# Experts: four groups of two gathers in place of the first two groups of four

## The chip, the cores and the metric

The kernel runs on one core of a Trainium2 chip. The metric is the device time of one execution in microseconds (us), median of several runs; lower is better.

## The reference

Two transformer blocks over 512 tokens of width 1024, all in float32. The first block is a mixer (attention beside a gated linear recurrence), then the expert layer, then a gated projection. The second block has two layers, each with a mixer and a feed-forward part. The change touches the expert layer only:

```
q = (ht @ w_q).reshape(T, 8, 2, 128)
s = einsum('thpc,hpnc->thpn', q, sub_keys)      # scores of 128 keys, twice a head
v1, i1 = top_k(s[:, :, 0], 16);  v2, i2 = top_k(s[:, :, 1], 16)
cand = v1[..., :, None] + v2[..., None, :]      # 256 candidates
top_s, pos = top_k(cand, 16)                    # 16 experts of 16384 a head and token
g = softmax(top_s)
a = einsum('thkd,td->thk', u[idx], ht)          # row of u with the token
out = einsum('thk,thkd->td', gelu(a) * g, v[idx])
```

## The kernel before, in words

The stage is `peer` (L1168). Its tokens are cut into 32 units of 128 partitions: a partition is one token of 32 (`TOK`) and one head of four, so a unit is 32 tokens with four heads. Four units (`QUAD`), called j = 0 to 3, are one of eight supers (`SUPERS`): a tile t of 128 tokens with one half of the heads. For each unit there are 16 experts s a partition, and each (super, j, s) is one gather: POOL's indirect DMA (L1296) brings to each of the 128 partitions one row of `peer_uv`, 2048 floats, the row of u and the row of v side by side, 1 MB in all. There are 8 x 4 x 16 = 512 gathers.

A gather lands in one of the slots of `pair` (nine at first, `EARLY`; a tenth, `pair_last`, is added when the projections no longer need its place). Then, group by group of mostly four gathers:

- DVE takes the dot product of each u row with the token's row (L1742) into `a`;
- ACT takes gelu of the group's few values (L1583);
- DVE multiplies by the softmax weight into `wt` (L1750);
- ACT makes one 128x32 matrix `diag` a gather from `spread` scaled with `wt` (L1588);
- PE multiplies `diag` with the v row, two halves of 512 columns (L1471), and adds it into `po`. Unit j writes the 32 rows `po[j * TOK:(j + 1) * TOK]`. The last matmul of the group raises `used`.

POOL issues the gathers in the order of the groups, and one that reuses a slot waits until the group that last read this slot is used:

```
elif before is not None:
    pool.wait_ge(used, before + 1)
```

Nothing else frees a slot, and `used` counts whole groups.

Beside this runs what makes the experts' numbers. The query projections for tile 0 are done ahead (`project_first`, L1303); those of the other 384 columns come one by one as `project_rest(i)` (L1317), eight of them, and after them eight of 512 columns, `project(i)` (L1329). PE multiplies into `acc`, ACT copies out to `qT` (`take_rest`, L1508). `project_rest(i)` with i of 2 or more waits until ACT has taken number i - 2. `score(u)` gives a unit's scores, `tokens(n)` turns token rows, and DVE picks the 16 experts of a unit in four parts (`pick`): best keys, other keys, best candidates, names and weights. SP loads the projection weights for `project` in 1 MB chunks; the first of these loads waits for `made` of 2, which is the end of `project_rest(1)`.

The order of all this is written out by hand, in tables over the group number g. `sequence()` (L1109) lists which gathers are in which group, `pick_times()` (L1125) how many parts of picking DVE does behind which group (-1 is before the first), `slots()` (L1140) gives slots, and `rest_at`, `project_at`, `tokens_at` and the like (L1231 and after) say behind which group each other piece stands. Every engine walks the groups in order and puts these pieces between them. PE's last pieces before group 0 are `project_rest(0)`, `score(3)`, `project_rest(1)`, `project_rest(2)`; ACT's are `take_rest(0)`, `score(3)`, `take_rest(1)`.

Of the kernel before, what the change touches and what calls it, by code (L numbers as in the profile page):

```python
# [32 lines left out]
PH, PK, PN, PX = 8, 16, 128, 128 * 128  # L33
# [1068 lines left out]
SUPERS = [(0, 0), (1, 0), (0, 1), (1, 1), (2, 0), (2, 1), (3, 0), (3, 1)]  # L1102
QUAD, TOK = 4, 32
RING, EARLY = 10, 9
DONE = 3 * P
SOON = 14


def sequence():  # L1109


    first = [[(0, 0), (0, 1), (0, 2), (0, 3)], [(0, 4), (0, 5), (1, 0), (1, 1)], [(0, 6), (0, 7), (1, 2), (1, 3)],
             [(0, 8), (0, 9), (1, 4), (1, 5)]]
    first += [[(0, 10), (1, 6), (1, 7), (2, 0)], [(0, 11), (1, 8), (2, 1), (2, 2)]]
    first += [[(0, 12 + i), (1, 9 + i), (2, 3 + i), (3, i)] for i in range(4)]
    first += [[(1, 13 + i), (2, 7 + i), (3, 4 + 2 * i), (3, 5 + 2 * i)] for i in range(2)]
    first += [[(1, 15), (2, 9), (2, 10), (3, 8)], [(2, 11), (2, 12), (3, 9), (3, 10)], [(2, 13), (2, 14), (3, 11), (3, 12)],
              [(2, 15), (3, 13), (3, 14), (3, 15)]]
    out = [[(0, j, s) for j, s in group] for group in first]
    for su in range(1, len(SUPERS)):  # L1120
        out += [[(su, j, s) for j in range(QUAD)] for s in range(PK)]
    return out[:-1] + [out[-1][0:2], out[-1][2:3], out[-1][3:4]]


def pick_times():  # L1125


    counts = {-1: 8, 0: 2, 1: 2, 2: 2, 3: 2, 4: 0, 15: 2}
    counts.update({5: 0, 6: 0})
    counts.update({7 + i: 2 for i in range(8)})  # L1130
    todo = [(u, part) for u in range(QUAD * len(SUPERS)) for part in range(4)]
    times, g = {}, -1
    while todo:
        n = counts.get(g, 1)
        times[g], todo = todo[:n], todo[n:]
        g += 1
    return times


def slots(groups):  # L1140


    queue, found, filled = [(s, None) for s in range(EARLY)], [], [0] * RING
    for g, group in enumerate(groups):
        if g == PK:
            queue = [(s, -1) for s in range(EARLY, RING)] + queue
        for _ in group:
            s, before = queue.pop(0)
            filled[s] += 1
            found.append((s, before, filled[s]))  # L1150
            queue.append((s, g))
    return found
# [15 lines left out]
def peer(core, following):  # L1168
# [6 lines left out]
    with Stage(core) as st:  # L1175
# [31 lines left out]
        plain = h_rows[:, 0, :, :].rearrange("p j d -> p (j d)")  # L1207
        hp = plain[:, 0:KT * DONE].rearrange("p (k s) -> p k s", k=KT)
        w_proj = core.hT[:, 0:4, :].rearrange("p k s -> p (k s)")
# [18 lines left out]
        ident = core.mats["ident"]  # L1228
        w = core.dram["w_peer"]

        late = 2 * PK * 3  # L1231
        project_at = {g: 8 + g - 5 for g in range(5, 13)}
        tokens_at = {start + n: 2 * QUAD * t + n for t, start in ((1, 7), (2, 3 * PK + 3), (3, 4 * PK + 3)) for n in range(2 * QUAD)}
        out_at = {3 * PK: 0, 4 * PK: 1, late: 2}
        back_at = {3 * PK + 2: 0, 4 * PK + 2: 1, late: 2}
        lift_at = {late - 8 + n: n for n in range(KT)}
        gate_at = {late + 4 + n: n for n in range(KT)}
        next_at = late + 4 + KT + 1
# [8 lines left out]
        def shut(n):  # L1247

            return plain[:, KT * DONE + n % 2 * DONE:KT * DONE + (n % 2 + 1) * DONE]

        rest_at = {g: (3 + g,) for g in range(5)}

        def scored_at(g):

            return [u for u in range(QUAD, units) if at_group[u, 0] == g + 2]
# [46 lines left out]
        def _(pe):  # L1302
# [14 lines left out]
            def project_rest(i):  # L1317
                if i < 2:
                    pe.wait_ge(first_taken, i + 1)
                else:  # L1320
                    pe.wait_ge(taken, i - 1)
                for k in range(KT):
                    if i == 0:
                        pe.wait_ge(normed, KT + k + 1)
                    last = pe.matmul(acc[:, i % 2, P:S], ring[i // 2][:, k * 256 + i % 2 * P:k * 256 + (i % 2 + 1) * P], core.hT[:, k, P:S],
                                     start=(k == 0), stop=(k == KT - 1))
                last.then_inc(made, 1)
# [53 lines left out]
            def sums_done():  # L1381

                pe.wait_ge(squared, 2)
                for k in range(KT):
                    last = pe.matmul(pt[:, 0:DONE], core.mats["ones"][:, :], hp[:, k, :], start=(k == 0), stop=(k == KT - 1))
                last.then_inc(summed, 1)
# [12 lines left out]
            def gate(n):  # L1399
# [7 lines left out]
                for k in range(KT):  # L1407
                    if n == 0:
                        pe.wait_ge(lift_normed, k + 1)
                    last = pe.matmul(acc[:, n % 2, 0:DONE], gate_ring[n // 2 % 2][:, k * 256 + n % 2 * P:k * 256 + (n % 2 + 1) * P], hp[:, k, :],  # L1410
                                     start=(k == 0), stop=(k == KT - 1))
                last.then_inc(gate_made, 1)

            def soon(n):
# [7 lines left out]
                for k in range(KT):  # L1422
                    if n == 0:
                        pe.wait_ge(soon_normed, k + 1)
                    last = pe.matmul(acc[:, n % 2, 0:DONE], soon_ring[n // 2 % 2][:, k * 256 + n % 2 * P:k * 256 + (n % 2 + 1) * P],
                                     core.hT[:, k, 0:DONE], start=(k == 0), stop=(k == KT - 1))
                last.then_inc(soon_made, 1)
# [28 lines left out]
            project_rest(0)  # L1456
            score(3)
            project_rest(1)
            project_rest(2)
            begun = set()  # L1460
            for g, group in enumerate(groups):
                for i, (su, j, s) in enumerate(group):
                    t = SUPERS[su][0]
# [3 lines left out]
                for half in range(2):  # L1467
                    for i, (su, j, s) in enumerate(group):
                        t, quad = SUPERS[su]
# [3 lines left out]
                                         start=((t, j, half) not in begun), stop=(quad == 1 and s == PK - 1), skip_group_check=True)  # L1473
# [29 lines left out]
        def _(act):  # L1503
# [4 lines left out]
            def take_rest(i):  # L1508
                act.wait_ge(made, i + 1)
                act.activation(qT[:, i, P:S], acc[:, i % 2, P:S], ACT.Copy).then_inc(taken, 1)  # L1510
# [5 lines left out]
            def score(u):  # L1516
                act.wait_ge(scored, u + 1)
                if u >= 2:
                    act.wait_ge(keyed, u - 1)
                act.activation(sc[:, u % 2, :, :], ps[:, :, :], ACT.Copy).then_inc(sc_ready, 1)  # L1520
# [6 lines left out]
            def exponentials(u):  # L1527
                act.wait_ge(summing, u + 1)
                act.activation(ex[:, :], ex[:, :], ACT.Exp, accum_out=tot[:, 0:1]).then_inc(expd, 1)
# [50 lines left out]
            for g, group in enumerate(groups):  # L1580
                size = len(group)
                act.wait_ge(dotted, starts[g] + size)
                act.activation(ge[:, g % 4, 0:size], a[:, g % 4, 0:size], ACT.Gelu_apprx_tanh).then_inc(gelu_done, 1)  # L1583
                act.wait_ge(wt_ready, g + 1)
                if g >= 3:
                    act.wait_ge(used, g - 2)
                for i in range(size):
                    act.activation(diag[:, g % 3, i, :], spread[:, :], ACT.Copy, scale=wt[:, g % 4, i:i + 1]).then_inc(diag_ready, 1)  # L1588
                for u in scored_at(g - 1):
                    score(u)  # L1590
                for u, part_ in times.get(g, []):
                    if part_ == 3:
                        exponentials(u)
                if g == 0:
                    take_rest(2)
                for i in rest_at.get(g - 1, ()):
                    take_rest(i)
                if g - 1 in project_at:
                    project(project_at[g - 1])
                if g - 1 in tokens_at:  # L1600
                    tokens(tokens_at[g - 1])
                if g in out_at:
                    out(out_at[g], g)
                if g == late + 1:
                    act.wait_ge(added, 6)
                    squares(squared)
                if g == late + 3:
                    act.preload_act_table_set(LN_EXP)
                    act.wait_ge(summed, 1)
                    inverse_root(act, core.rstd[:, 0:DONE], pt[:, 0:DONE], D, core.eps[:, 0:1], logged, 0).then_inc(rooted, 1)  # L1610
                if g - 1 in gate_at:
                    gate(gate_at[g - 1])
                if g - 1 in lift_at:
                    lift(lift_at[g - 1])
                if g == next_at:
                    act.wait_ge(lifted, KT)
                    squares(next_squared)
                if g == next_at + 2:
                    act.preload_act_table_set(LN_EXP)
                    act.wait_ge(next_summed, 1)  # L1620
                    inverse_root(act, core.rstd[:, 0:DONE], pt[:, 0:DONE], D, core.eps[:, 0:1], logged, 1).then_inc(next_rooted, 1)
                if g == next_at + 3:
                    soon_shift()
                if g - 1 in soon_at:
                    soon(soon_at[g - 1])
# [1677 lines left out]
```

## Time and profile before

| | us |
|---|---|
| median of three runs | 3299.95 |
| the three runs | 3292.05, 3299.95, 3301.63 |
| the profiled execution, its own time | 3293.69 |
| its span | 3291.9 |
| PE busy in it | 2581.9 (78%) |
| DVE busy | 2048.9 (62%) |
| ACT busy | 736.8 (22%) |
| POOL busy | 649.0 (20%) |

Times in the trace are counted from the span's start. The profiled execution takes 1.8 us more than its span. The expert stage's gathers lie between 584 and 1930 us.

In the rows below an instruction's line stands behind its engine, then output and input tile. Behind `x` is how many instructions were merged. In brackets is the time for which the engine had stood idle and what ended that. PE's float32 matmuls show as two records each.

### The profile page before, as it was taken

What the parts mean: (1) busy time and instruction counts of PE and PEld (TensorE: products, weight loads), DVE (VectorE), ACT (ScalarE), POOL (GpSimd) and SP (SyncE); (2) the same over time, 40 slices, a digit from 0 to 9 for tenths busy, and PEclk for the clock granted to TensorE, in tenths of its full rate; (3) what the DMA queues carried; (4) which work ended last, traced back from release to release, by engine and by line L of the source; (5) the groups of instructions that cost most, each with busy time, mean ns of one, the idle gap of its engine ahead of it and who ended that gap; (6) DMA issues with size and microseconds to landing.
All of it is one profiled execution on the core that took longest, in us unless ns stands there. A gap on an engine that the chain in (4) does not pass through costs nothing. (4 is left out here: it accounts for less than half of the span.)

```text
span 3291.9 us, 34612 instructions
## 1 busy us (share of the span) xinstructions
PE 2581.9 (78%) x13120; PEld 1490.9 (45%) x13120; DVE 2048.9 (62%) x4464; ACT 736.8 (22%) x1676; POOL 649.0 (20%) x649
## 2 busy tenths in 40 slices
PE   9999899895333453434575779999999998999998
PEld 4554545441000121101132347458844476878887
DVE  6676831777777777677776439547487686465422
ACT  2144211222111222212343221122111232211000
POOL 1211000344444444444444310000000000000000
PEclk9999999997656666657787889999999999999999
DMA  6764212799999999999999983022255563122222
GB/s 213 259 238 159 77 64 90 305 420 409 421 421 419 416 417 417 419 416 419 416 418 415 420 340 124 26 80 77 90 192 214 204 224 124 64 88 80 89 90 77
DMA packets 120567, 810.93 MB, mean 246 GB/s; under 512 B 13936, under 2 KB 16496, under 8 KB 32464
## 3 DMA queue, kind: packets, MB, share of 16 engines
q0 software_dynamic: 91312, 619.09, 46.6%
q1 hardware_dynamic: 29088, 189.62, 15.5%
q8 instruction: 104, 1.70, 0.2%
q14 instruction: 63, 0.52, 0.0%
HBM read 779.30 MB, written 29.36 MB: 246 GB/s over the span
## 5 line engine op out<-in xcount | busy, mean ns | idle before, releaser
L1471 PE MATMUL po<-pair,diag 128*32 128x512 f32 x1868 | 432.6, 925 | 495.4 <-ACT diag L1588 495.0
L1742 DVE SCALAR_TENSOR_TENSOR pair<-pair,shared 128x1024 f32<-128x1024 f32 x467 | 566.7, 1225 | 327.4 <-DMA pair<-in_peer_uv,idx 315.1
L1296 POOL DMA_INDIRECT pair<-in_peer_uv,idx x467 | 529.1, 1133 | 859.7 <-PE po L1471 540.8
L1471 PEld LDWEIGHTS po<-pair,diag 128*32 128x32 f32 x1868 | 77.5, 145 | 731.7 <-ACT diag L1588 581.2
L1583 ACT ACTIVATE ge<-a 128x4 f32<-128x4 f32 (+1 forms) x130 | 26.7, 205 | 949.3 <-DVE pair L1742 929.4
L1471 PE MATMUL po<-shared,diag 128*32 128x512 f32 x180 | 144.9, 953 | 109.3 <-ACT diag L1588 109.3
L2175 PE MATMUL acc<-a,ring 128*128 128x512 f32 x512 | 220.9, 592 | 0.0
L2175 PEld LDWEIGHTS acc<-a,ring 128*128 128x128 f32 x512 | 97.3, 190 | 122.0 <-issue 122.0
L1862 DVE TENSOR_TENSOR weight_sums<-ring 128x512 f32<-128x512 f32 x53 | 36.7, 692 | 167.5 <-DMA ring<-in_w_fc 151.3
L1886 PE MATMUL bank<-hT,ring 128*128 128x256 f32 x592 | 139.9, 379 | 0.0
L1886 PE MATMUL bank<-hT,weight_sums 128*128 128x256 f32 x592 | 139.8, 379 | 0.0
L520 PE MATMUL acc<-hT,first 128*128 128x512 f32 x304 | 133.8, 594 | 0.0
L1588 ACT ACTIVATE diag<-spread,wt 128x32 f32<-128x32 f32 x512 | 122.7, 309 | 31.8 <-DVE wt L1750 31.2
L520 PE MATMUL acc<-hT,other 128*128 128x512 f32 x288 | 127.9, 598 | 1.7 <-DVE mg L1038 1.7
L886 DVE SCALAR_TENSOR_TENSOR mg<-mg,c_row 128x1024 f32<-128x1024 f32 x96 | 114.5, 1220 | 17.4 <-DMA mg<-in_ada_w 15.8
L1886 PEld LDWEIGHTS bank<-hT,ring 128*128 128x128 f32 x592 | 112.5, 190 | 19.1 <-issue 4.3
L1886 PEld LDWEIGHTS bank<-hT,weight_sums 128*128 128x128 f32 x592 | 112.5, 190 | 15.3
L471 POOL DMA_DIRECT2D mg<-in_ada_w x96 | 52.4, 546 | 322.6 <-DVE mg L886 313.4
L1471 PEld LDWEIGHTS po<-shared,diag 128*32 128x32 f32 x180 | 22.3, 147 | 154.2 <-ACT diag L1588 124.4
L520 PEld LDWEIGHTS acc<-hT,first 128*128 128x128 f32 x304 | 57.1, 190 | 72.0 <-issue 71.9
L520 PEld LDWEIGHTS acc<-hT,other 128*128 128x128 f32 x288 | 54.3, 192 | 70.4 <-issue 70.3
L2590 DVE SCALAR_TENSOR_TENSOR conv<-apad,cols,conv 128x512 f32<-128x512 f32 x120 | 81.4, 747 | 0.1
(543 smaller groups left out, 4547.7 us busy)
## 6 DMA issues: line engine op xcount, KB each, us to landing
ring<-in_w_fc SPq DMA_DIRECT2D x62, 1024.0 KB, 4.8
mg<-in_ada_w POOLq DMA_DIRECT2D x96, 512.0 KB, 5.0
tab<-s_tables SPq DMA_DIRECT2D x16, 1664.0 KB, 6.4
first<-in_w_first SPq DMA_DIRECT2D x14, 1024.0 KB, 7.1
other<-in_w_first SPq DMA_DIRECT2D x14, 1024.0 KB, 6.9
s_tables<-weight_sums POOLq DMA_DIRECT2D x8, 1664.0 KB, 6.6
s_tables<-table POOLq DMA_DIRECT2D x8, 1664.0 KB, 6.2
shared<-in_w SPq DMA_DIRECT2D x10, 1024.0 KB, 16.1
```

What stands on the lines that cost most here:

```text
L471: pool.dma_start(ada[:, m % 4, :], w[m // 2 * P:(m // 2 + 1) * P, m % 2 * D:(m % 2 + 1) * D]).then_inc(ada_landed[m % 4], 16)
L520: last = pe.matmul(out, w[:, k * 256 + j * P:k * 256 + (j + 1) * P], src[:, k, :], start=(k == 0), stop=(k == KT - 1))
L886: dve.scalar_tensor_tensor(ada[:, m % 4, :], ada[:, m % 4, :], 1.0, c_row[:, :], ALU.mult, ALU.mult, accum_out=core.mod[:, m:m + 1]).then_ ...
L1296: pool.indirect_dma_start(out=place[at], out_offset=None, in_=core.dram["peer_uv"][:, :], in_offset=bass.IndirectOffsetOnAxis(ap=idx[:, su ...
L1471: last = pe.matmul(po[j * TOK:(j + 1) * TOK, t % 2, half * 512:(half + 1) * 512], diag[:, g % 3, i, :], place[at][:, D + half * 512:D + (h ...
L1583: act.activation(ge[:, g % 4, 0:size], a[:, g % 4, 0:size], ACT.Gelu_apprx_tanh).then_inc(gelu_done, 1)
L1588: act.activation(diag[:, g % 3, i, :], spread[:, :], ACT.Copy, scale=wt[:, g % 4, i:i + 1]).then_inc(diag_ready, 1)
L1742: dve.scalar_tensor_tensor(row, row, 1.0, h_rows[:, t % 2, j, :], ALU.mult, ALU.mult, accum_out=a[:, g % 4, i:i + 1]).then_inc(dotted, 1)
L1862: dve.tensor_tensor(s[0], a21, a22, ALU.add).then_inc(self.ready, 1)
L1886: last = pe.matmul(out, weight(k), tokens(k), start=(start and k == 0), stop=(k == 3), skip_group_check=True)
L2175: last = pe.matmul(acc[:, j % 3, :], w[:, k * P:(k + 1) * P], a[:, f, :], start=(f == 0), stop=(f == N1 - 1))
L2590: last = dve.scalar_tensor_tensor(conv[:, j, :], apad[:, j, tap:tap + S], taps[:, j, tap:tap + 1], conv[:, j, :], ALU.mult, ALU.add)
```

## The change

The first two groups, [(0,0),(0,1),(0,2),(0,3)] and [(0,4),(0,5),(1,0),(1,1)] as (j, s), become four groups of two with the same eight gathers in the same order. `MORE` = 2 moves all later tables by two groups. `project_rest(2)` no longer stands before group 0 on PE but behind group 1; ACT takes it behind group 2. `project_rest(3)` and `(4)` stand behind groups 2 and 3, `(5)` to `(7)` behind the groups that held them before, now 4 to 6. The picking parts of unit 2 go behind new groups 1 and 3, those of unit 3 behind 4 and 5.

```diff
+MORE = 2
@@ sequence
-    first = [[(0, 0), (0, 1), (0, 2), (0, 3)], [(0, 4), (0, 5), (1, 0), (1, 1)], [(0, 6), (0, 7), (1, 2), (1, 3)],
+    first = [[(0, 0), (0, 1)], [(0, 2), (0, 3)], [(0, 4), (0, 5)], [(1, 0), (1, 1)], [(0, 6), (0, 7), (1, 2), (1, 3)],
              [(0, 8), (0, 9), (1, 4), (1, 5)]]
@@ pick_times
-    counts = {-1: 8, 0: 2, 1: 2, 2: 2, 3: 2, 4: 0, 15: 2}
-    counts.update({5: 0, 6: 0})
-    counts.update({7 + i: 2 for i in range(8)})
+    counts = {-1: 8, 0: 0, 1: 2, 2: 0, 3: 2, 4: 2, 5: 2, 6: 0, 7: 0, 8: 0}
+    counts.update({9 + i: 2 for i in range(9)})
@@ slots
-        if g == PK:
+        if g == PK + MORE:
@@ peer
-        late = 2 * PK * 3
-        project_at = {g: 8 + g - 5 for g in range(5, 13)}
+        late = 2 * PK * 3 + MORE
+        project_at = {g: 8 + g - 7 for g in range(7, 15)}
...
-        rest_at = {g: (3 + g,) for g in range(5)}
+        rest_at = {1: (2,), 2: (3,), 3: (4,), 4: (5,), 5: (6,), 6: (7,)}
@@ PE, before the groups
             project_rest(1)
-            project_rest(2)
@@ ACT, in the groups
-                if g == 0:
-                    take_rest(2)
                 for i in rest_at.get(g - 1, ()):
                     take_rest(i)
```

## Rows read from the trace of the kernel before

**Rows 1.** The page, the span in 40 slices: PE, DMA share, GB/s.

```profile
PE   9999899895333453434575779999999998999998
DMA  6764212799999999999999983022255563122222
GB/s 213 259 238 159 77 64 90 305 420 409 421 421 419 416 417 417 419 416 419 416 418 415 420 340 124 26 80 77 90 192 214 204 224 124 64 88 80 89 90 77
```

**Rows 2.** Busy time by stretches of the expert stage, with granted clock, DMA share, GB/s.

```profile
core 0: us, PE busy (x) PEld busy (x) DVE busy (x) ACT busy (x) POOL busy (x), PEclk, DMA share, GB/s
609.40:613.20 3.80, 3.80 (x13) 2.27 (x12) 2.06 (x13) 2.56 (x7) 0.00 (x0) 1.00 0.85 289
613.20:623.10 9.90, 9.90 (x25) 3.13 (x25) 9.32 (x30) 3.25 (x9) 1.39 (x2) 1.00 0.03 6
623.10:653.00 29.90, 28.52 (x102) 12.60 (x101) 23.43 (x67) 7.72 (x18) 13.35 (x14) 1.00 1.00 410
653.00:750.00 97.00, 90.40 (x530) 38.10 (x530) 71.15 (x210) 27.08 (x75) 39.75 (x35) 0.98 1.01 421
750.00:752.00 2.00, 2.00 (x17) 1.08 (x10) 2.00 (x5) 0.00 (x0) 1.70 (x2) 1.00 0.72 254
752.00:1928.00 1176.00, 579.27 (x3228) 191.38 (x3227) 805.79 (x1965) 282.16 (x792) 511.55 (x454) 0.70 1.01 417
```

**Rows 3.** Timeline of POOL, 540 to 760 us: start, length, what.

```profile
595.62 0.94 POOL L1296 DMA_INDIRECT pair<-in_peer_uv,idx  x1 [0.30 <-issue]
621.41 0.94 POOL L1296 DMA_INDIRECT pair<-in_peer_uv,idx  x1 [24.84 <-PE po L1471]
...
639.81 1.54 POOL L1296 DMA_INDIRECT pair<-in_peer_uv,idx  x1 [4.64 <-PE po L1471]
```

**Rows 4.** Timeline of PE, 560 to 660 us.

```profile
608.83 5.32 PE L1325 MATMUL acc<-hT,shared 128*128 128x384 f32 x16
614.08 7.05 PE L1471 MATMUL po<-pair,diag 128*32 128x512 f32 x16
621.06 5.43 PE L1325 MATMUL acc<-hT,shared 128*128 128x384 f32 x16
626.42 3.65 PE L1471 MATMUL po<-pair,diag 128*32 128x512 f32 x16
...
635.88 3.65 PE L1471 MATMUL po<-pair,diag 128*32 128x512 f32 x16 [0.46 <-ACT diag L1588]
```

**Rows 5.** Timeline of ACT, 560 to 660 us.

```profile
609.53 1.28 ACT L1583 ACT_TABLE_LOAD   x1
610.83 0.21 ACT L1583 ACTIVATE ge<-a 128x4 f32<-128x4 f32 x1
611.27 0.96 ACT L1588 ACTIVATE diag<-spread,wt 128x32 f32<-128x32 f32 x4 [0.23 <-DVE wt L1750]
```

**Rows 6.** Timeline of DVE, 560 to 660 us.

```profile
598.99 1.22 DVE L1742 SCALAR_TENSOR_TENSOR pair<-pair,shared 128x1024 f32<-128x1024 f32 x1
...
611.15 0.48 DVE L1643 MAX8 v<-sc 128x8 f32<-128x128 f32 x2
...
614.56 1.23 DVE L1742 SCALAR_TENSOR_TENSOR pair<-pair,shared 128x1024 f32<-128x1024 f32 x1
...
619.65 0.42 DVE L1643 MAX8 best<-hit 128x8 f32<-128x256 f32 x1
...
625.46 1.23 DVE L1742 SCALAR_TENSOR_TENSOR pair<-pair,shared 128x1024 f32<-128x1024 f32 x1
```

**Rows 7.** Timeline of PE, 660 to 830 us.

```profile
688.39 1.93 PE L1471 MATMUL po<-pair,diag 128*32 128x512 f32 x16 [0.94 <-ACT diag L1588]
700.83 2.96 PE L1471 MATMUL po<-pair,diag 128*32 128x512 f32 x16 [2.14 <-ACT diag L1588]
```

**Rows 8.** Stretches of different granted clock, columns as in rows 2.

```profile
585.50:599.10 13.60, 7.61 (x85) 5.31 (x86) 7.44 (x28) 2.11 (x6) 7.31 (x8) 0.50 0.98 377
701.50:704.90 3.40, 3.40 (x36) 1.35 (x32) 3.16 (x11) 3.37 (x6) 0.83 (x1) 0.51 1.01 419
```

More of the change, by code:

```diff
@@ L1229, in peer @@
         w = core.dram["w_peer"]
-        late = 2 * PK * 3
-        project_at = {g: 8 + g - 5 for g in range(5, 13)}
-        tokens_at = {start + n: 2 * QUAD * t + n for t, start in ((1, 7), (2, 3 * PK + 3), (3, 4 * PK + 3)) for n in range(2 * QUAD)}
-        out_at = {3 * PK: 0, 4 * PK: 1, late: 2}
-        back_at = {3 * PK + 2: 0, 4 * PK + 2: 1, late: 2}
+        late = 2 * PK * 3 + MORE
+        project_at = {g: 8 + g - 7 for g in range(7, 15)}
+        tokens_at = {start + n: 2 * QUAD * t + n for t, start in ((1, 9), (2, 3 * PK + MORE + 3), (3, 4 * PK + MORE + 3)) for n in range(2 * QUAD)}
+        out_at = {3 * PK + MORE: 0, 4 * PK + MORE: 1, late: 2}
+        back_at = {3 * PK + MORE + 2: 0, 4 * PK + MORE + 2: 1, late: 2}
         lift_at = {late - 8 + n: n for n in range(KT)}
```

## The prediction

> **What bounds the kernel now.** I read the page's slices first [rows 1]. The reader is to see that from slice 8 to slice 22 the DMA engines are full at 409 to 421 GB/s while PE is at 3 to 5 tenths in much of it: the expert stage is bound by the transfer of its gathers. The table by stretches [rows 2] sharpens this: DMA share 1.00 from 623.1 to 653, 1.01 from there to 750 and from 752 to 1928. One gather is 128 rows of 2048 floats, 1.0486 MB, and at 421 GB/s takes 2.5 us. When every gather's transfer follows on the last, the stage ends later or earlier by just the time in which the DMA engines stood still. That time is one hole: from 613.2 to 623.1 the share is 0.03. So 9.9 us is what any change in this place could win at most, 0.30% of 3294. The stretch before it (609.4 to 613.2) holds SP's 1 MB load, which stays; the 2 us at 750, with a share of 0.72, are the only other hole.
>
> Why the hole: nine gathers are issued without waiting, the last at 595.62, and the tenth only at 621.41, when PE has finished group 0 [rows 3]. The timeline of PE shows what group 0 waits for [rows 4]: project_rest(1) until about 608.9, project_rest(2) until 614.1, then sixteen records of group 0 in 7.0 us, until 621.1. POOL issues 0.3 us behind that, and the DMA engines start 1.7 us after POOL's issue (621.41 to 623.1).
>
> Durations I take from this: a project_rest costs 5.36 us (621.06 to 626.42). Group 0 costs 6.98 us, group 1 and group 2 cost 3.6 us, with the same sixteen records each [rows 4]. A late group takes 1.93 [rows 7]. The difference is in what they write: group 0 is four gathers of j = 0, so all write the same 32 rows of po; groups 1 and 2 have two of j = 0 and two of j = 1; the late one has four different j. Gathers of one j run one behind the other at 1.75 us each, those of different j side by side.
>
> **The change part by part.** All times of day below are on the clock of this trace.
>
> Before 608.9 nothing differs: same picking, same projections 0 and 1. The two dots of group 0 start at 598.99 as now [rows 6] and are early.
>
> Removed in front of group 0 on PE: project_rest(2), 5.3 us. But this isn't what comes free. ACT works in order, and its gelu stands behind take_rest(1), which ends at 609.5, and behind a table load of 1.28 us. So gelu is at 610.83 and the first diag at 611.27, four in 0.96 us, with or without the change [rows 5]. With two diags PE can start at 611.8. It starts at 614.1 now, so 2.3 us come free, and PE stands idle for 2.8 us (609.0 to 611.8), which it doesn't do now.
>
> Groups 0 and 1 on PE: two gathers each, both of j = 0, 3.49 us each. Group 0 ends at 615.3 and group 1 at 618.8. The dots of group 1 run from 611.3 to 613.7, since no picking stands in front of them any more; with 1.0 us for gelu, wt and two diags they are ready at 614.7, in time.
>
> Then PE is the one that is late, and what runs beside it is worked out only to see that it hides. project_rest(2) to 624.2; group 2 (j = 0 twice) 3.49, to 627.7; project_rest(3) to 633.0; group 3 (j = 1 twice) 3.49, to 636.5; project_rest(4) to 641.9; group 4 (old group 2) 3.6, to 645.4. DVE: picking 3.4 us (611.15 to 614.56 now), dots of group 2 to 619.7, of group 3 to 622.5; ACT holds group 3's gelu back until it has taken project_rest(2) at 624.7, still 8 us early; picking 5.8 us (619.65 to 625.46 now), dots of group 4 to 635.8 [rows 6], diag at 637.2, needed at 641.9. All hidden by PE. If PE were faster, group 4 could start 4.7 us sooner at most.
>
> The cost in it: old group 1 was two j side by side in 3.6 us; split into (0,4),(0,5) and (1,0),(1,1), its halves run one behind the other, with a projection between them: 6.98. That is 3.4 us added to PE in front of everything after. Add 2.8 idle, less 0.4 that PE waited in front of old group 2 [rows 4]: old group 2 ends at 639.5, new group 4 at 645.4, 5.9 us later, though group 0 ends 5.8 us sooner.
>
> Now the gathers (numbered from 0). Issue is 0.3 and DMA start 2.0 us behind the end of a group.
> - 9 and 10 behind group 0: DMA from 617.3 to 622.3. Hole before it, from 613.2: 4.1 us.
> - 11 and 12 behind group 1: no hole, to 627.3.
> - 13 and 14 behind group 2: from 629.6 to 634.6. Hole 2.3 us.
> - 15 and 16 behind group 3: from 638.5 to 643.5. Hole 3.9 us.
> - 17 to 20 behind group 4: from 647.4 to 657.4. Hole 3.9 us.
> - 21 to 24 behind group 5. Its PE chain is project_rest(5) 5.4 and 3.6 us: 654.4. No hole, and none after it, since each four gathers bring 10 us of transfer and PE's round is 9 us here.
>
> Holes: 14.2 us, against 9.9 now. The stage loses 4.3 us. Today there is no second hole, because four gathers (10 us) come behind each group and the round is 9 us; the change hands out two gathers (5 us) for a round of 8.85 us (5.36 + 3.49), twice.
>
> The clock: the new 2.8 us of idle time on PE is an operation that today's trace doesn't have here. An idle time of 2.14 us in front of 700.83 is followed by a granted clock of 0.51 (1.2 GHz) from 701.5 to 704.9, and the sixteen records take 2.96 us; one of 0.94 us in front of 688.39 is followed by none, 1.93 us [rows 7, 8]. The new idle is longer than 2.14, so I take a drop of the same length, 3.4 us at half speed, which loses 1.7 us of PE work. It falls into groups 0 and 1. Everything on PE is later by 1.7 and the first hole grows by that (9 and 10 from 619.0); the others stay: holes of 15.9 us, +6.0. The bounds are no drop (0) and one as long as that of 585.5 to 599.1, where 13.6 us went at 0.50: 6.8 us of PE. I take 1.7, whose row is nearest in what came before it.
> The Trainium skill, "TensorE: Matmul & The Clock Gate", section "HAM oscillation — how this bites in real kernels", holds that only an idle gap longer than the one here sends the clock down. By that rule the drop doesn't come and the sum is +4.3; the trace speaks against it so far, with 0.51 behind 2.14 us.
>
> The rest. Two more groups cost two more gelus, wt products and semaphore rounds on ACT and DVE, some 1 us, behind PE's chain. SP's load at made = 2 keeps its place, as that count still comes at 609; the next ones wait for the eighth projection, which moves with the groups. POOL's order of gathers is the same, and unit 2's names, wanted for gather 19, are ready by 632 where PE lets it go at 645. All later tables move by two groups with the work they stand beside. Cost 0 for these; if an item sat in a full spot it would show as another hole like the one at 750, so 1 us either way.
>
> **The base.** The sum is against the profiled execution: 3293.7 + 6.0 = 3299.7. The median of the three runs is 6.3 us above it, though, and the runs reach from 3292.1 to 3301.6. The middle of all four values is (3293.7 + 3299.95) / 2 = 3296.8, and from there 3302.8. I forecast 3303.
>
> **The rivals.**
> - No clock drop (what the page's rule gives): +4.3, 3301. For it: PE was busy for 13 us before the idle time. Against it: the row of 2.14 us.
> - Later holes are hidden: only the first hole counts, 4.1 us in place of 9.9, so -5.8, 3291. For it: group 0 ends 5.8 us sooner beyond doubt, and POOL can issue sooner. Against it: it needs the PE chain from 618.8 to 645.4 to be 6 us shorter, so gathers of one j running side by side, which old group 0 with 7.05 us denies.
> - Slower: PE's clock stays down through groups 0 and 1, as in 585.5 to 599.1, until 625.6. Then holes are 7.6, 1.8, 3.8, 3.9 and 3.9, together 21.0, +11.1, 3308. It decides if the clock is still 0.50 when group 1 ends. For it: that long drop is only 10 us back. Against it: PE is full from 611.8 on, and the drop of 701.5 was over after 3.4 us of full work.
> - The change doesn't do what it says: something else (the projections' weights, ACT) holds group 0 at 614, and what is won and lost cancels: 0, 3297.
>
> **How the numbers follow.** Forecast 0.44, no drop 0.20, later holes hidden 0.12, long drop 0.12, nothing 0.12. What a measurement of this kernel can tell from no change is about 0.3%, 10 us. The forecast, the rival without a drop and the one of no effect lie inside; the hidden holes at -5.8 too, and it passes 10 us only by the spread of runs; the long drop lies at the edge, and the forecast passes it when the medians' own spread of some 5 us adds to it. Within: 0.81; slower: 0.13; faster: 0.06, as no case wins more than the 9.9 us of the hole. The range goes from 3294, which leaves out most of the hidden holes, to 3311, the long drop with 3 us of spread.
>
> **What would show it.** POOL's tenth gather should be issued at 615.6 to 617.3 in place of 621.4. DMA's share should show four holes before 650 in place of one. PE's records of L1471 should come in eights of 3.5 us for four groups, in front of them 2.8 us of idle time at 609, then a clock of 0.50 for some 3.4 us. The gather behind new group 4 should be issued at 646 to 648, where its like is at 639.81 today. The forecast is wrong if eight records take 1.8 us, if DMA stays full from 617 on, or if the stage's last gather is issued sooner than now.

## The result, and the profile after

The changed kernel takes 3308.1 us (median of 15 runs, 3299.3 to 3313.3); the kernel before took 3300.9 us in 15 runs of its own. The ratio is 1.0022, with a 95% interval of 1.0012 to 1.0033: some 7 us slower, and below the 0.3% that the text ahead set for a clear change. The changed kernel was run again later beside two others: 1.0018 (1.0008 to 1.0027).

PE in the changed kernel, timeline from 590 to 680 us (start, length, what, idle time before and what ended it). The new trace runs some 2 us later than the old one before anything has changed; its first gather is issued at 586.25 and not 583.98. So times of the two traces are compared by their distance from the first gather.

```profile
605.15 5.43 PE L1325 MATMUL acc<-hT,first 128*128 128x384 f32 x16
613.44 8.75 PE L1470 MATMUL po<-pair,diag 128*32 128x512 f32 x16 [2.86 <-ACT diag L1587]
622.12 5.43 PE L1325 MATMUL acc<-hT,shared 128*128 128x384 f32 x16
627.48 3.62 PE L1470 MATMUL po<-pair,diag 128*32 128x512 f32 x8
631.03 5.43 PE L1325 MATMUL acc<-hT,shared 128*128 128x384 f32 x16
636.38 3.62 PE L1470 MATMUL po<-pair,diag 128*32 128x512 f32 x8
639.93 5.43 PE L1325 MATMUL acc<-hT,shared 128*128 128x384 f32 x16
645.29 3.65 PE L1470 MATMUL po<-pair,diag 128*32 128x512 f32 x16
```

The reader is to see three things against [rows 4]. PE stands idle for 2.86 us in front of group 0, where it did not before. Groups 0 and 1 (merged in one row, 8 records each) take 8.75 us, not 7.0. Groups 2 and 3 have half the records of an old group and take 3.6 us each, as much as a whole one. POOL shows what that does to the gathers; these are the rows that answer to [rows 3]:

```profile
597.89 0.94 POOL L1296 DMA_INDIRECT pair<-in_peer_uv,idx  x1 [0.31 <-issue]
619.03 1.88 POOL L1296 DMA_INDIRECT pair<-in_peer_uv,idx  x1 [20.19 <-PE po L1470]
...
631.37 1.41 POOL L1296 DMA_INDIRECT pair<-in_peer_uv,idx  x1 [6.49 <-PE po L1470]
...
640.28 0.94 POOL L1296 DMA_INDIRECT pair<-in_peer_uv,idx  x1 [6.25 <-PE po L1470]
...
649.22 0.94 POOL L1296 DMA_INDIRECT pair<-in_peer_uv,idx  x1 [6.76 <-PE po L1470]
```

Counted from the first gather, the tenth is issued 32.8 us behind it and not 37.4: the change does hand out the first slot sooner. But the gather behind group 4 is issued at 63.0 us where its like stood at 55.8 [rows 3]: 7.1 us later. The stretches, with the same columns as [rows 2]:

```profile
612.00:615.10 3.10, 1.66 (x3) 0.49 (x4) 2.44 (x5) 1.15 (x4) 0.00 (x0) 0.79 0.80 299
615.10:621.70 6.60, 6.60 (x14) 1.46 (x12) 5.89 (x27) 0.94 (x4) 2.37 (x2) 0.84 0.11 26
621.70:632.70 11.00, 11.00 (x31) 4.81 (x30) 6.54 (x19) 3.24 (x9) 3.90 (x4) 1.00 0.94 374
632.70:633.60 0.90, 0.90 (x4) 0.57 (x3) 0.83 (x3) 0.00 (x0) 0.59 (x2) 1.00 0.55 82
633.60:639.50 5.90, 5.90 (x17) 2.13 (x15) 5.56 (x15) 2.20 (x4) 0.43 (x1) 1.00 0.89 335
639.50:642.00 2.50, 2.50 (x9) 1.27 (x8) 2.38 (x15) 0.73 (x4) 1.42 (x2) 1.00 0.22 52
642.00:647.80 5.80, 5.80 (x23) 2.47 (x23) 5.47 (x13) 0.72 (x3) 0.46 (x1) 1.00 0.90 343
647.80:650.90 3.10, 3.10 (x12) 1.39 (x9) 2.89 (x13) 2.52 (x7) 1.38 (x2) 1.00 0.13 32
```

Four holes, 6.6, 0.9, 2.5 and 3.1 us, stand where there was one of 9.9 [rows 2]. And between them the rate isn't the full one: two gathers move in 5.9 us at 335 GB/s and in 5.8 at 343, where a full stretch has 421. The second of these pairs, cut in two, shows that most of this is lost at its start, while the DMA engines already count as busy (share 0.79, 169 GB/s):

```profile
641.60:643.10 1.50, 1.50 (x6) 0.92 (x5) 1.43 (x6) 0.00 (x0) 0.86 (x1) 1.00 0.79 169
643.10:647.80 4.70, 4.70 (x20) 1.77 (x20) 4.43 (x11) 0.72 (x3) 0.00 (x0) 1.00 0.94 382
```

**One measure for all runs.** So a hole costs its own length and a slow start. Both are in the bytes that arrive in a fixed time. I take the 94 us from the first gather's first packet, in which the early order of work differs between the kernels, and count the loss as 94 x (1 - rate / 420). The rows are the kernel before and the changed kernel; the changed kernel's repetition (e9_after_again below) has 334 GB/s in the same window:

```profile
585.70:679.70 94.00, 83.32 (x364) 38.53 (x368) 60.84 (x174) 21.68 (x61) 32.27 (x32) 0.93 0.89 362
```

```profile
588.00:682.00 94.00, 82.84 (x346) 37.00 (x347) 58.07 (x167) 20.46 (x56) 31.92 (x32) 0.93 0.85 336
```

362 GB/s is a loss of 13.0 us, 336 one of 18.8, 334 one of 19.2: +5.8 and +6.3 us. In the 1150 us behind this window both kernels move 417 GB/s, but that average hides a difference in its first 100 us. The kernel before, then the changed one:

```profile
679.70:779.70 100.00, 86.38 (x574) 36.97 (x568) 81.60 (x259) 30.77 (x80) 44.95 (x37) 0.95 1.00 413
682.00:782.00 100.00, 88.30 (x584) 37.64 (x582) 78.73 (x243) 31.02 (x81) 45.25 (x37) 0.98 1.00 406
```

By the same formula these are 1.7 and 3.3 us, so 1.6 us more for the changed kernel: the short hole near 751 [rows 2] is gone, and two others stand near 760 and 774. In the repetition it is 407 GB/s. Behind that both move 418.

The profiled spans differ by 13.4 us. Of that 2.3 lie ahead of the first gather, where nothing differs, 5.8 and 1.6 are this loss, 1.6 lie in the last groups (below, under the hardware), and the other 2.1 behind the expert stage, where nothing differs either. A pair of single profiles can't be read for the total; the ratio over the runs can.

### The profile page after: what moved, and what is told of

The parts are those of the page before. It is cut to its first block and busy times, and to the rows that moved or that the text cites. A ratio compares the mean times of both kernels' runs of the same rounds, so it can differ in the third digit from the quotient of the medians.

```text
span 3305.3 us, 34617 instructions
## 1 busy us (share of the span) xinstructions
PE 2588.6 (78%) x13120; PEld 1487.4 (45%) x13120; DVE 2048.8 (62%) x4465; ACT 737.1 (22%) x1678; POOL 647.7 (20%) x649
## 5 line engine op out<-in xcount | busy, mean ns | idle before, releaser
L1470 PE MATMUL po<-pair,diag 128*32 128x512 f32 x1868 | 440.7, 933 | 496.7 <-ACT diag L1587 496.7
```

Of the source, the lines that this page charges most:

```text
L1470: last = pe.matmul(po[j * TOK:(j + 1) * TOK, t % 2, half * 512:(half + 1) * 512], diag[:, g % 3, i, :], place[at][:, D + half * 512:D + (h ...
```

## The experiments

Two theories. Holes: the stage is bound by transfer, and the loss is the time in which the DMA engines are idle or slow at the stage's start, because PE hands slots back later in sum; its parts are gathers of one j behind each other, half clock behind the idle time, and PE's order. Group count: two more groups cost two more rounds through POOL, DVE, ACT and PE, wherever and however they stand.

"Loss" below is against the kernel before's 13.0 us, by the measure above, from a single profile, in the 94 us window; a difference of some 1 us in it shouldn't be read. "Measured" is the ratio with its interval and, times 3301 us, in us.

**e1_warm.**

```diff
             project_rest(1)
+            pe.wait_ge(taken, 1)
+            for k in range(4):
+                pe.matmul(acc[:, 0, P:S], ring[1][:, k * 256:k * 256 + P], core.hT[:, k, P:S], start=True, stop=True,
+                          skip_group_check=True)
             begun = set()
```

> The changed kernel, and on PE behind project_rest(1) four matmuls of 384 columns whose result nobody reads, in the 2.9 us in which PE stood idle in front of group 0. Holes (the transfer engines' idle time is what the stage loses, and half clock behind the idle time makes the first hole longer): the clock stays at 1.00 through groups 0 and 1, their sixteen records take 7.0 us and not 8.75, the tenth gather is issued about 0 to 1 us sooner and the later groups 1.7 us sooner; the first hole is 5 to 6.6 us, the sum of holes 11.3 against 13.0 of the changed kernel, total 1.7 us below the changed kernel, some 5 us above the kernel before. Group count (the loss is what two more rounds through four engines cost, wherever they stand): no change against the changed kernel, 7 us above before.

PE's timeline of this kernel, from 595 to 665 us:

```profile
610.78 2.74 PE L1461 MATMUL acc<-hT,shared 128*128 128x384 f32 x8
613.80 7.05 PE L1474 MATMUL po<-pair,diag 128*32 128x512 f32 x16 [0.28 <-ACT diag L1591]
```

Groups 0 and 1 take 7.05 us instead of 8.75, with the idle time filled and all else alike. The tenth gather is issued 31.1 us behind the first, 1.7 and 2.0 us sooner than in the two traces of the changed kernel; 0 to 1 was expected. Loss +4.5 us (342 GB/s), 1.3 to 1.8 below the changed kernel's. Measured 1.0014 (1.0004 to 1.0023), +4.6 us. The step in PE's rows is shown; that the whole kernel gained by it fits (4.6 against 7.3 and 5.9) but the intervals overlap.

**e2_mixed.**

```diff
-... [(0, 4), (0, 5)], [(1, 0), (1, 1)], ...
+... [(0, 4), (1, 0)], [(0, 5), (1, 1)], ...
```

> The changed kernel with groups 2 and 3 as [(0,4),(1,0)] and [(0,5),(1,1)] instead of [(0,4),(0,5)] and [(1,0),(1,1)]: still four groups of two, but two different j in each. Holes: eight records in 1.8 us, not 3.5, so gathers 13 and 14 come 1.7 us sooner and 15 to 20 3.5 us sooner; holes 2 and 3 go, the fourth stays at about 2.9, the first at 6.6: 9.5 together against 13.0, total 3.5 us below the changed kernel and about as the kernel before plus 0 to 3. Group count: as the changed kernel, 7 us above before.

PE's timeline, from 595 to 665 us:

```profile
612.16 8.73 PE L1470 MATMUL po<-pair,diag 128*32 128x512 f32 x16 [2.86 <-ACT diag L1587]
620.82 5.43 PE L1325 MATMUL acc<-hT,shared 128*128 128x384 f32 x16
626.18 1.91 PE L1470 MATMUL po<-pair,diag 128*32 128x512 f32 x8
628.02 5.43 PE L1325 MATMUL acc<-hT,shared 128*128 128x384 f32 x16
633.37 1.91 PE L1470 MATMUL po<-pair,diag 128*32 128x512 f32 x8
```

Eight records with two different j take 1.91 us, with one j 3.62. Loss +1.1 us (357 GB/s), measured 1.0004 (0.9993 to 1.0015), +1.3 us. That is some 5 us less loss than in the changed kernel, where 3.5 were expected.

The edit does one thing more, and that accounts for most of the surplus. POOL issues the gathers in the order of the groups, so it now issues five gathers of unit 0 before the first of unit 1, and not six. In the six traces of kernels with five (this one, e5_order twice, e7, e8, e10) project_rest(0) starts on PE 10.6 to 10.8 us behind the first gather; in the seven with six it starts 12.0 to 12.2 us behind. So PE comes to group 0 sooner, and the tenth gather is issued 31.1 us behind the first and not 32.8 or 33.1. These 1.7 to 2.0 us have nothing to do with what a group writes, as groups 0 and 1 are all of j = 0 in both kernels. What PE waits for there is ACT's copy for `tokens`, which starts 7.4 us behind the first gather here and 8.7 in the changed kernel; its own wait the profile puts down to no instruction. Why it ends sooner with five is open, and no run separates the two effects.

So one j behind the other is some 3 us of the loss, an estimate from these differences, and still its largest part. Group count would give +7 here, since the groups are as many and all tables the same, or +5 if the 1.7 to 2.0 us are granted it; the measured interval ends at +5.0. That speaks against it but only just; e5_order, e8_split and e10_table below, which beat the kernel before with the same number of groups, say more.

**e3_groups_only.**

```diff
-        rest_at = {1: (2,), 2: (3,), 3: (4,), 4: (5,), 5: (6,), 6: (7,)}
+        rest_at = {1: (3,), 3: (4,), 4: (5,), 5: (6,), 6: (7,)}
@@ PE, before the groups
             project_rest(1)
+            project_rest(2)
@@ ACT, in the groups
+                if g == 0:
+                    take_rest(2)
```

> The changed kernel's groups, but project_rest(2) back in front of group 0, (3) behind group 1, none behind group 2, (4) behind group 3. Holes: PE isn't idle in front of group 0, no half clock; group 0 ends at 617.6 on the clock of the trace before. Holes of 6.4, 2.3 and 2.5 us, 11.2 in all: 1.3 us above the kernel before. Group count: 7 us above before, since the groups are the same.

Loss +4.0 us (344 GB/s), measured 1.0011 (0.9999 to 1.0022), +3.6 us. More than the +1.3 of the expectation. The holes themselves were near it (6.6, 1.1 and 2.5 us, against 6.4, 2.3 and 2.5), so what the expectation lacked is again the slow transfer behind each: it counted a gather at 2.5 us throughout. It also lacked a second idle time of PE, in front of new group 4:

```profile
640.88 5.33 PE L1471 MATMUL po<-pair,diag 128*32 128x512 f32 x16 [2.08 <-ACT diag L1588]
```

The granted clock was 0.50 from 641.5 to 644.9, and the group takes 5.33 us and not 3.65. So up to 2.08 + 1.7 us of delay in front of the third hole belong to this and not to the groups as such; how much of the +4.0 that is, no run separates.

**e4_proj_only.**

```diff
-        rest_at = {g: (3 + g,) for g in range(5)}
+        rest_at = {0: (2,), 1: (3,), 2: (4,), 3: (5, 6), 4: (7,)}
@@ PE, before the groups
             project_rest(1)
-            project_rest(2)
@@ ACT, in the groups
-                if g == 0:
-                    take_rest(2)
```

> The kernel before with its groups of four, but project_rest(2) moved behind group 0, (3) behind group 1, (4) behind 2, (5) and (6) behind 3, (7) behind 4. Holes: ACT's take_rest(1) and table load hold group 0 until 612.3 instead of 614.1, PE idle for 3.3 us, then half clock for 3.4 us: group 0 takes 8.7 us and ends at 621.0, as before. First hole 9.9 as before, one of 1.3 behind group 4: total +1 us. Had the projection been what held group 0, it would be 5 us less. Group count: 0, as the groups are the kernel's before.

PE's timeline, from 605 to 670 us:

```profile
604.65 5.43 PE L1325 MATMUL acc<-hT,first 128*128 128x384 f32 x16
613.37 8.69 PE L1470 MATMUL po<-pair,diag 128*32 128x512 f32 x16 [3.29 <-ACT diag L1587]
...
650.42 10.59 PE L1325 MATMUL acc<-hT,shared 128*128 128x384 f32 x32
```

Taking 5.3 us of projection from in front of group 0 changed nothing in when group 0 ends (12.1 us behind project_rest(1)'s end at 609.9; before, 12.2 us behind 608.8): 3.3 us of it became idle time and 1.7 half clock. The loss is +2.2 us (352 GB/s) and lies behind the two projections in one place (the row at 650.42), where a hole opens at 664; measured 1.0008 (0.9996 to 1.0021), +2.6 us, not told apart from 0.

**e5_order**, run twice.

```diff
-    first = [[(0, 0), (0, 1), (0, 2), (0, 3)], [(0, 4), (0, 5), (1, 0), (1, 1)], [(0, 6), (0, 7), (1, 2), (1, 3)],
-             [(0, 8), (0, 9), (1, 4), (1, 5)]]
-    first += [[(0, 10), (1, 6), (1, 7), (2, 0)], ...
+    first = [[(0, 0), (0, 1), (1, 0), (1, 1)], [(0, 2), (0, 3), (1, 2), (1, 3)], [(0, 4), (0, 5), (1, 4), (1, 5)],
+             [(0, 6), (0, 7), (0, 8), (1, 6)]]
+    first += [[(0, 9), (0, 10), (1, 7), (2, 0)], ...
@@ POOL
+            places = [0, 1, 4, 5, 8, 2, 3, 6, 7] + list(range(EARLY, sum(len(group) for group in groups)))
```

> The kernel before, with the gathers used in an order that mixes j from the first group on: [(0,0),(0,1),(1,0),(1,1)], [(0,2),(0,3),(1,2),(1,3)], [(0,4),(0,5),(1,4),(1,5)], [(0,6),(0,7),(0,8),(1,6)], [(0,9),(0,10),(1,7),(2,0)], then as before; POOL issues the first nine with those of unit 0 first. Holes: group 0 takes 3.6 us, not 7.0, and ends at 617.7; the tenth gather is issued 3.4 us sooner, the hole is 6.5 instead of 9.8, total -3.4 us. If the hole isn't what costs: 0.

> The same kernel as e5_order, for a tighter interval. Holes: -4 to -5 us (5.1 us less transfer idle time in its trace), so a ratio of 0.9985 to 0.9988. If holes don't set the time: 1.000.

PE's timeline, then the stretches, of the first trace:

```profile
609.24 5.32 PE L1328 MATMUL acc<-hT,shared 128*128 128x384 f32 x16
614.49 3.65 PE L1474 MATMUL po<-pair,diag 128*32 128x512 f32 x16
```

```profile
615.40:620.70 5.30, 5.30 (x22) 2.25 (x19) 4.99 (x12) 0.20 (x1) 1.98 (x2) 1.00 0.08 19
620.70:749.80 129.10, 121.10 (x635) 51.40 (x634) 98.93 (x292) 37.23 (x100) 55.19 (x48) 0.99 1.01 415
```

The first and the tenth gather on POOL, same trace:

```profile
587.43 0.99 POOL L1299 DMA_INDIRECT pair<-in_peer_uv,idx  x1 [207.43 <-DVE idx L1690]
...
618.42 1.52 POOL L1299 DMA_INDIRECT pair<-in_peer_uv,idx  x1 [17.16 <-PE po L1474]
```

Group 0 takes 3.65 us instead of 7.05. One hole of 5.3 us, and the transfer is full behind it up to 749.8, where a short one follows (0.8 us at 72 GB/s). The tenth gather is issued 31.0 us behind the first in both traces, where the kernel before has 37.4: 6.4 us sooner, of which group 0 gives 3.4. The other 3.0 lie ahead of it. POOL issues five gathers of unit 0 first and not six, and project_rest(0) starts 1.5 us sooner (see e2_mixed); and it takes 5.43 us in place of 6.92, with half clock for 6.8 us there (591.5 to 598.3) and not 13.6 [rows 8]. So this kernel tests the order of use together with POOL's order of issue, and its gain isn't that of the first alone.

Loss -5.4 and -4.3 us (386 and 381 GB/s). Measured 0.9992 (0.9980 to 1.0003) and 0.9987 (0.9978 to 0.9996): -2.6 and -4.3 us. The first alone shows no change; the second does.

**e6_early and e7_both.** e6 is e4 with ACT's `take_rest(1)` behind group 0's diags instead of ahead of its gelu; e7 is e5 and e6 together.

```diff
             score(3)
-            take_rest(1)
             act.wait_ge(spread_set, 1)
@@ ACT, in the groups
-                if g == 0:
-                    take_rest(2)
+                if g == 0:
+                    take_rest(1)
```

> The kernel before, its groups kept, but ACT does group 0's gelu and diags ahead of take_rest(1), and project_rest(2) is behind group 0, (3) behind 1, (4) behind 2, (5) and (6) behind 3, (7) behind 4. Holes: diag is ready by 606, so PE starts group 0 straight behind project_rest(1) at 609.0 with no idle time and no half clock, and ends it at 616.0; the hole is 4.8 us, and one of 1.3 behind group 4: total -3.8 us. If ACT's order isn't what holds group 0: as e4_proj_only.

> e5_order and e6_early together. Group 0 from 609.0 to 612.6. Holes of 1.4 in front of the tenth gather and 1.3 behind group 4: 2.7 against 9.8, total -7.2 us against the kernel before. If something else than the holes bounds the stage, less: below -4 would mean that the full stretch of PE (703 to 765) now opens a hole of its own.

e6: group 0 starts at 611.10, straight behind project_rest(1), and takes 7.05 us; holes of 4.4 and 1.8 us, for 4.8 and 1.3 expected. Loss -2.2 us (372 GB/s), measured 1.0001 (0.9991 to 1.0012): the gain in front is partly given back behind the double projection, and nothing is left that the runs can tell. e7 missed by far: loss +2.0 us (353 GB/s), measured 1.0002 (0.9991 to 1.0014), where -7.2 was expected. ACT's and PE's rows of e7_both say why:

```profile
607.72 1.28 ACT L1584 ACT_TABLE_LOAD   x1 [5.78 <-DVE pair L1743]
609.02 0.20 ACT L1584 ACTIVATE ge<-a 128x4 f32<-128x4 f32 x1
```

```profile
610.53 6.48 PE L1473 MATMUL po<-pair,diag 128*32 128x512 f32 x16 [3.68 <-ACT diag L1589]
...
642.42 7.04 PE L1473 MATMUL po<-pair,diag 128*32 128x512 f32 x16 [1.96 <-ACT diag L1589]
649.39 10.59 PE L1328 MATMUL acc<-hT,shared 128*128 128x384 f32 x32
```

With gathers of unit 1 in group 0, its dots wait for the seventh gather, whose dot ends at 607.7; ACT's table load then stands behind that wait, PE is idle for 3.68 us and loses the clock: group 0 takes 6.48 us and not 3.65. Most of what was to be won in front went that way: the first hole is 7.0 us, where 1.4 was expected, though still less than the 9.9 before, and the tenth gather is issued 32.7 us behind the first and not 37.4. The rest was lost behind it. The group at 642.42 came late and slow, the double projection followed, and two holes of 1.3 and 2.6 us opened at 650.8 and 662.9: from 649.3 to 670.3 the rate is 303 GB/s, a loss of 5.9 us, where the kernel before moves 422. Up to there e7 was 3.9 us ahead (359 against 333 GB/s over the first 63 us).

**e8_split and e10_table.** e8 mends this in e7: the projections 2 to 7 are cut between their pairs of matmuls and spread evenly, by a function that issues pairs `lo` to `hi`, eight to a projection, with the waits of `project_rest` (its body is left out below). e10 adds one gelu that nobody reads, so that the table load lies beside the wait.

```diff
+            def project_part(lo, hi):
...
+        cuts = [16 + x for x in (2, 11, 20, 29, 38, 48)]
@@ PE
+            project_part(16, cuts[0])
...
+                if g < 5:
+                    project_part(cuts[g], cuts[g + 1])
@@ ACT, e10_table only
             act.wait_ge(spread_set, 1)
+            act.activation(ge[:, 3, 0:1], spread[:, 0:1], ACT.Gelu_apprx_tanh)
```

> e7_both, with the six projections that are left (2 to 7) cut between their 8 pairs of matmuls instead of standing whole: 2 of the 48 ahead of group 0, then 9, 9, 9, 9 and 10 behind groups 0 to 4. Holes: no round has 10.6 us of projection any more, so the hole behind group 4 (2.6 us in e7_both) goes and that behind group 3 (1.3 us) too or nearly; PE's idle time ahead of group 0 is 1.3 us shorter (2.4 us), which may or may not keep the clock at 1.00. With the clock kept: group 0 in 3.6 us, hole in front of the tenth gather 3.5 to 4.5 us; with it lost, 6.5. Total holes 4 to 7 against 9.8: 3 to 6 us below the kernel before. If holes don't set the time: 0, as measured for e7_both.

> e8_split, and on ACT a gelu of one value nobody reads, behind score(3), so that the table load of 1.28 us stands beside the wait for the dots and not behind it. Holes: group 0 starts 1.3 us sooner (2.5 us idle on PE become 1.2), the first hole is 2.4 us instead of 3.7; the stage 1.3 us shorter than e8_split, ratio 0.998 to 0.9985 against the kernel before. If holes don't set the time: as e8_split, 0.9987.

PE in e8_split, then ACT and PE in e10_table:

```profile
609.15 1.45 PE L1326 MATMUL acc<-hT,shared 128*128 128x384 f32 x4
613.08 3.65 PE L1485 MATMUL po<-pair,diag 128*32 128x512 f32 x16 [2.47 <-ACT diag L1601]
```

```profile
601.12 1.28 ACT L1593 ACT_TABLE_LOAD   x1
602.41 0.20 ACT L1593 ACTIVATE ge<-spread 128x1 f32<-128x1 f32 x1
606.82 0.20 ACT L1597 ACTIVATE ge<-a 128x4 f32<-128x4 f32 x1 [4.21 <-DVE pair L1756]
```

```profile
608.33 3.65 PE L1485 MATMUL po<-pair,diag 128*32 128x512 f32 x16 [1.03 <-ACT diag L1602]
```

e8: its holes are 3.7 us and one of 1.2 near 750; loss -5.6 us (387 GB/s), measured 0.9987 (0.9979 to 0.9996), -4.3 us. e10: PE's idle time is 1.03 us instead of 2.47, the first hole is 3.3 us where 2.4 was expected; loss again -5.6 (387 GB/s), measured 0.9985 (0.9975 to 0.9995), median 3295.7 us. Both kernels beat the one before by 4 to 5 us, and e8 stood 9 us below the changed kernel, timed side by side (3298.3 and 3307.5). They aren't told apart from each other or from e5_order.

The 1.3 us that e10 was to win did not show in the rate, and PE's rows say where they went. The tenth gather is issued 29.6 us behind the first, and 29.9 in e8: only 0.3 us sooner. In e10 the granted clock was 0.50 for 10.2 us (585.9 to 596.1) ahead of group 0, in e8 for 6.8 (591.4 to 598.2), and project_rest(0) took 6.83 us and not 5.71. That took back 1.1 us. Half clock of 6.8 to 13.6 us stands there in every trace, so it isn't e10's edit that made it; but one trace of each kernel can't tell how often it is long.

**e9_after_again.**

> The changed kernel unaltered, beside the same runs of the kernel before as the two others of this call. Holes: first one 6.6 us and about 13 us in all as in its first trace, ratio 1.001 to 1.003. A second trace also shows how much of the rest of the span repeats: its stage was 9.0 us longer than before's from the first gather's issue to the stage's end, of which holes give 3.6 and the last group's half clock 1.6; both theories leave 3.7 open, which comes back only if it belongs to the kernel.

Holes of 6.2, 2.4 and 3.0 us (12.6 us with a last one later), idle time of 2.86 us and 8.75 us for groups 0 and 1 once more. Measured 1.0018 (1.0008 to 1.0027). The stage is again 9.3 us longer than before's (from 586.29 to 1949.24 us; before from 583.98 to 1937.67), so that belongs to the kernel or to what goes with it. The 3.7 us that the expectation left open are for the larger part the slow restarts, which busy shares don't show: with them the first 94 us give 6.3 us, and the last groups give 1.6. The other 1.4 are the 100 us that follow: 407 GB/s against 413 there are another 1.4.

**Over all runs.** Loss against the kernel before by the rate in the first 94 us, the same by the rate in the first 194 us (14.8 us in the kernel before, at 388 GB/s), and measured difference, in us:

| kernel | loss, 94 us | loss, 194 us | measured (95%) |
|---|---|---|---|
| changed, twice | +5.8, +6.3 | +7.4, +7.9 | +7.3 (4.0 to 10.9), +5.9 (2.6 to 8.9) |
| e1_warm | +4.5 | +5.1 | +4.6 (1.3 to 7.6) |
| e3_groups_only | +4.0 | +5.1 | +3.6 (-0.3 to 7.3) |
| e4_proj_only | +2.2 | +2.8 | +2.6 (-1.3 to 6.9) |
| e7_both | +2.0 | +2.3 | +0.7 (-3.0 to 4.6) |
| e2_mixed | +1.1 | +1.8 | +1.3 (-2.3 to 5.0) |
| e6_early | -2.2 | -1.8 | +0.3 (-3.0 to 4.0) |
| e5_order, twice | -5.4, -4.3 | -5.1, -1.4 | -2.6 (-6.6 to 1.0), -4.3 (-7.3 to -1.3) |
| e8_split | -5.6 | -4.2 | -4.3 (-6.9 to -1.3) |
| e10_table | -5.6 | -4.6 | -5.0 (-8.3 to -1.7) |

In every row both losses lie inside the measured interval. The kernels differ in groups, order and pieces; what they share is that the transfer lost at the start is the time lost at the end. Single rows of 2 us prove little; the ends of the table do. The two traces of e5_order, the same kernel, differ by 1.1 us in the shorter window and by 3.7 in the longer, so a loss from one trace is no sharper than that.

## Why the prediction was right

**The bound.** Right: "when every gather's transfer follows on the last, the stage ends later or earlier by just the time in which the DMA engines stood still". The table above is this sentence, with slow transfer added to standing still.

**What comes free in front of group 0.** Right: ACT's order held group 0. In e4_proj_only the projection is gone from in front of it and it ends no sooner; in e6_early, where ACT's order is changed as well, it starts straight behind project_rest(1). Idle time 2.86 us against 2.8.

**The clock.** Right: the stretch of the changed kernel behind the idle time has half the clock for as long as the drop that it was taken from [rows 8].

```profile
613.80:617.20 3.40, 3.40 (x5) 0.71 (x4) 3.06 (x16) 0.74 (x3) 0.00 (x0) 0.50 0.34 133
```

The rival without a drop falls, and so does the one with a long drop: 8.75 - 7.05 = 1.7 us.

**One j behind the other.** Right in size, 3.62 us for eight records where 3.49 were predicted, and e2_mixed shows it to be the largest term, some 3 us. The rival in which later holes are hidden needed these side by side.

**The dates.** From the first gather's issue on, the tenth was predicted at 33.3 us with the drop (617.28 on the old clock) and came at 32.8; the one behind group 4 at 63.4 and came at 63.0.

**The holes.** The sum held and its parts did not: with the drop, 5.8, 2.3, 3.9 and 3.9 us predicted, 6.6, 0.9, 2.5 and 3.1 measured. The step that failed is that two gathers move in 5.0 us from a standing start. They take 5.9. The transfer of a round then fills more of it and the hole looks shorter, but the next gathers come no sooner, so the loss stays: 13.1 us of holes less 9.9 is +3.2, and the rate makes it +5.8, where +6.0 was predicted. That the later holes came out short while the loss did not is no luck: PE's rounds set when the gathers come, whatever the transfer between them does.

Two smaller things weren't foreseen. The first hole is 0.8 us longer than predicted though the tenth gather is issued 0.5 us sooner: POOL's instruction for it takes 1.88 us and not 0.94, and only 66 GB/s arrive from 620.7 to 621.7. And the prediction has no hole behind group 4, with 1 us either way for items in a full spot; the changed kernel loses 1.6 us more than the one before in the 100 us that follow. Over 194 us the traces give +7.4 and +7.9. The runs' +7.3 and +5.9 can't tell that from +6.0, so how near the forecast of the change came is in part luck.

**The base.** The middle of four values, 3296.8, was too low: over 15 runs the kernel before has 3300.9. Of the 5.1 us between forecast and median, 4.1 are the base and the rest is the change.

## What to carry to other kernels

When a stage is bound by transfers into a ring of slots, ask of every change when each slot is handed back and how much transfer is handed out with it, compared with the length of the round; smaller groups free the first slot sooner but feed each round with less. Moving work from in front of a waiting instruction pays only if nothing else holds that instruction, and an idle PE can cost the clock on top. Before splitting work for latency, see which pieces run side by side only because they differ in their place: here another order of the same groups of four (e5_order, use and issue together) gave what the split was to give. When a trial wins more than its sum says, compare the rows ahead of the place that was changed too: in e2_mixed and e5_order a part of the gain lay there.

## What the runs showed of the hardware

**Idle time and clock.** There was no single length of idle time in front of a drop. 2.86 us (changed), 3.29 (e4) and 3.68 (e7) in front of group 0 brought half clock. 1.96 us in front of 642.42 in e7_both was followed by 7.04 us for a group that takes 5.34 at 1.00 in e8_split, and 2.08 us in e3_groups_only by 5.33 us for one that takes 3.65. But 2.47 us in e8_split brought none: its group 0 takes 3.65. Nor did 1.89 us in front of 656.72 in the kernel before (3.63 us, clock 1.00). The Trainium skill, "TensorE: Matmul & The Clock Gate", section "HAM oscillation — how this bites in real kernels", asks for a longer idle gap than 1.96, 2.86 or 3.29 us before the clock falls; the traces disagree with it at these three. What decides between them and the 1.89 and 2.47 us without a drop, no run here was made to show.

**The last groups.** The same code took 5.43 us in the profile before and 6.16 in the one of the changed kernel, in a group row behind 2.66 us of idle time in both. The timelines of the end of the stage, before and changed:

```profile
1926.14 5.43 PE L1425 MATMUL acc<-hT,first 128*128 128x384 f32 x16
```

```profile
1933.89 0.62 PE L1470 MATMUL po<-shared,diag 128*32 128x512 f32 x1 [2.66 <-ACT diag L1587]
...
1935.63 1.06 PE L1470 MATMUL po<-shared,diag 128*32 128x512 f32 x1
...
1936.66 6.16 PE L1425 MATMUL acc<-hT,first 128*128 128x384 f32 x16
```

From the last gather's issue to the end of the stage it is 19.9 or 21.5 us, and the two profiles of e5_order, the same kernel, have one each. The changed kernel has 21.5 in both of its profiles. In the changed kernel the granted clock was 0.50 from 1934.8 to 1938.2; in the kernel before it was 1.00 from 1924.3 to 1937.0. So 1.6 us of the difference between two profiled spans can be the clock at the end, which isn't tied to a kernel; whether the change makes it likelier, two profiles don't tell.

**Restart.** In the changed kernel a gather stream that had run dry moved its next two gathers at 335 and 343 GB/s, some five sixths of the full 421. Most of that is lost in the first 1.5 us (142 GB/s from 633.1, 169 from 641.6), and the rest stays somewhat below the full rate (369 and 382). The holes in front of these two were 0.9 and 2.5 us; behind the 9.9 us of the kernel before, the first 1.0 us has 197 GB/s and the next 5.0 us 398. So a short hole costs as slow a start as a long one. Why the start is slow, no run shows.
